# A decoder layer's input projection split into rounded products from its twelfth tile on, with its side work moved

**Profile.** How to read it: one execution, slowest core, us unless ns; L and a number is a source line. 1 busy time by engine, 2 the same in 40 slices (tenths; PEclk the granted TensorE clock), 3 DMA queues, 4 the chain that set the end, 5 groups by cost and what they waited for, 6 DMA issues and landing times.

```text
span 1928.3 us, 34904 instructions
## 1 busy us (share of the span) xinstructions
PE 1811.1 (94%) x14876; PEld 1515.6 (79%) x14876; DVE 622.9 (32%) x1258; ACT 509.9 (26%) x1149; POOL 344.7 (18%) x246
## 2 busy tenths in 40 slices
PE   7999979999698998699999999999999999999997
PEld 4666646666588888456667779999999999999997
DVE  7542546511144444422314434111111111111145
ACT  3212653221144442201114314300330033003311
POOL 1010000000121211000010002333443333333530
PEclk9999989999799998899999989999999999999998
DMA  3110100100322210830013001111111111111202
GB/s 132 50 40 17 34 29 33 33 33 28 56 43 67 39 22 22 326 125 1 20 47 132 1 1 34 45 44 44 51 48 42 46 44 44 44 44 44 87 15 76
DMA packets 52333, 100.20 MB, mean 52 GB/s; under 512 B 7744, under 2 KB 34736, under 8 KB 51952
## 3 DMA queue, kind: packets, MB, share of 16 engines
q1 hardware_dynamic: 51168, 96.25, 15.8%
q0 software_dynamic: 1040, 2.12, 0.4%
HBM read 90.18 MB, written 7.58 MB: 51 GB/s over the span
## 4 chain that ended last, share of the span: by engine, by line
PE 54%; DVE 2%; POOL 2%; ACT 1%; issue 0%; DMA 0%; POOLq 0%; DVEq 0%; ACTq 0%
PE ps L1930 12%; PE ps L1931 12%; PE ps L1932 12%; PE ps L1808 11%; PE ps L1913 1%; PE ps L1778 1%; PE ps L1842 1%; PE ps L1771 1%; PE ps L1787 1%; POOL feat_r L1752 1%; PE ps L1854 0%; PE ps L1866 0%; POOL regH_r L1754 0%; PE ps L1761 0%; DVE feat L2237 0%
## 5 line engine op out<-in xcount | busy, mean ns | idle before, releaser
L1930 PE MATMUL ps<-feat_r,rows_r 128*128 128x352 f32 x1392 | 452.5, 325 | 9.9 <-DVE feat_r L2295 8.1
L379 PE MATMUL ps<-regH,regW 128*128 128x352 f32 x1296 | 395.2, 465 | 2.1 <-DVE regH L773 2.1
L379 PEld LDWEIGHTS ps<-regH,regW 128*128 128x128 f32 x1296 | 248.1, 193 | 140.3 <-issue 8.9
L1932 PE MATMUL ps<-feat_r,regW_r 128*128 128x352 f32 x1080 | 347.8, 322 | 0.0
L1930 PEld LDWEIGHTS ps<-feat_r,rows_r 128*128 128x128 f32 x1392 | 262.8, 189 | 11.5 <-issue 8.9
L1931 PE MATMUL ps<-regH_r,rows_r 128*128 128x352 f32 x768 | 247.1, 322 | 0.0
L1932 PEld LDWEIGHTS ps<-feat_r,regW_r 128*128 128x128 f32 x1080 | 203.9, 189 | 0.0
L1931 PE MATMUL ps<-feat_r,rows_r 128*128 128x352 f32 x624 | 201.4, 323 | 0.0
L2103 ACT ACTIVATE feat<-ps 128x352 f32<-128x352 f32 x96 | 44.5, 464 | 486.8 <-PE ps L1932 486.8
L2295 DVE TENSOR_TENSOR feat_r<-feat,feat_r (+1 forms) x96 | 55.1, 575 | 307.1 <-ACT feat_r L2107 307.1
L1931 PEld LDWEIGHTS ps<-regH_r,rows_r 128*128 128x128 f32 x768 | 144.9, 189 | 0.3 <-issue 0.2
(11 more groups left out here) (431 smaller groups left out, 2574.1 us busy)
## 6 DMA issues: line engine op xcount, KB each, us to landing
regW<-w_ff_in SPq DMA_DIRECT2D x45, 512.0 KB, 3.4
regW<-w_in_in SPq DMA_DIRECT2D x27, 512.0 KB, 3.5
regA<-xT_in SPq DMA_DIRECT2D x6, 1408.0 KB, 15.5
regA<-scr SPq DMA_DIRECT2D x80, 96.0 KB, 3.6
ext<-w_ff_in SPq DMA_DIRECT2D x15, 512.0 KB, 3.4
yT_out<-regA SPq DMA_DIRECT2D x12, 352.0 KB, 2.4
feat<-cv_in SPq DMA_DIRECT2D x8, 512.0 KB, 14.6
regH<-ck_in SPq DMA_DIRECT2D x8, 512.0 KB, 7.6
```

The source lines that it names most:

```text
L379: ins = pe.matmul(bank[:, 0:BW], ring[n % 3][:, k * P:(k + 1) * P], hv[:, k, blk(b)], start=(k == 0), stop=(k == KT - 1))
L1930: pe.matmul(bank[:, 0:BW], hi, rhs_hi(k, b), start=(k == 0), stop=False)
L1932: ins = pe.matmul(bank[:, 0:BW], lo, rhs_hi(k, b), start=False, stop=(k == KT - 1))
```

**Timings so far.**

| What | Value |
| --- | --- |
| Median of three runs | 1929.57 us |
| The profiled execution | 1930.19 us |
| Its span, first to last instruction | 1928.3 us |
| Mean granted TensorE clock (share of full) | 0.966 |
| TensorE matmuls busy | 1811.1 us, 94% |
| VectorE busy | 622.9 us, 32% |
| ScalarE busy | 509.9 us, 26% |
| GpSimd busy | 344.7 us, 18% |
| Landing of a weight tile, from issue | 3.5 us |

**Reference program.**

```python
h = rmsnorm(x, p['norm_mix'])
z = h @ p['w_in']
(d_q, d_k, d_v, d_beta, d_alpha, d_gate,
 l_q, l_k, l_v, l_i, l_f, l_o, s_u) = jnp.split(z, _split_points(), axis=-1)
qkv, new_conv = causal_conv_silu(jnp.concatenate([d_q, d_k, d_v], axis=-1), conv_buf, p['dn_conv_w'])
q = _l2norm(cq); k = _l2norm(ck)          # v is not normalised
beta = jax.nn.sigmoid(d_beta)
g = -jnp.exp(p['dn_a_log']) * jax.nn.softplus(d_alpha + p['dn_dt_bias'])
...
ys, new_re, new_im = s5_ssm(s_u, ...)
zg = jax.nn.gelu(ys)
s5_out = zg * jax.nn.sigmoid(zg @ p['s5_w_glu'] + p['s5_b_glu'])
```

**Modification.**

1. **Split.** From tile 11 on (`FIRST_SPLIT`), `B_` does three rounded matmuls for each of the 8 slices. GpSimd splits the weight tiles (two high buffers in `more`, the low part in place in the ring). The activations are split in place: ScalarE rounds `hv` into `regA` (`HI`, 8 copies for each block, after blocks 9.1, 9.2 and 10.0), VectorE subtracts (`LO`, after each block of tile 10, which still reads `hv` in full).
2. **Silu one block later.** `CV` is VectorE's alone; ScalarE's silu and square (`SI`) follow the eviction of the next tile's first block, no longer ahead of it.
3. **Sums one block apart.** `LS` is cut: blocks 0 and 1 after the next tile's last block, block 2 a block later. The eviction into `ext` waits for the sums block by block.
4. **Gate rows beside S5.** `R` moves from tiles 10 to 19 to tiles 3 to 9, its rows from `regA` to free rows of `zml` and `qkv`; the mask's DMA goes to the head of GpSimd's queue, the rows' six DMAs in SyncE's queue from its end to behind weight 13. Sigmoids of the gated linear unit go to `qkv`; GELU moves by a block, its product by a block.

```diff
-        sig = [regA[:, 6 * T + 352 * k:6 * T + 352 * (k + 1)] for k in range(6)]
+        sig = [qkv[:, 6 + k // NB, blk(k % NB)] for k in range(6)]
-        R6 = regA[0:6, 0:6 * T].rearrange("p (n t) -> p n t", n=6)
+        R6 = [zml[0:6, 10, :], qkv[0:6, 2, :], qkv[0:6, 3, :], qkv[0:6, 4, :], zml[0:6, 11, :], qkv[0:6, 5, :]]
+        FIRST_SPLIT = 11
...
-                 (3, 0): [("u1", 2), ("u1", 3)], (3, 1): [("u1s", 0), ("u1s", 1)], (3, 2): [("u2", 0), ("u2", 1)],
+                 (3, 0): [("u1", 2), ("u1", 3), ("R", 0)], (3, 1): [("u1s", 0), ("u1s", 1)], (3, 2): [("u2", 0), ("u2", 1)],
+                 (4, 0): [("u2", 2), ("u2", 3), ("R", 1)], (4, 1): [("u2s", 0), ("kf", 0)], (4, 2): [("kf", 1)],
+                 (5, 0): [("S", 0, 0), ("S", 0, 1), ("R", 2)], (5, 1): [("S", 1, 0), ("S", 1, 1)], (5, 2): [("S", 2, 0), ("S", 2, 1)],
+                 (6, 0): [("R", 3)],
+                 (7, 0): [("Y", 0, 0), ("Y", 0, 1), ("R", 4)], (7, 1): [("Y", 1, 0), ("Y", 1, 1)], (7, 2): [("Y", 2, 0), ("Y", 2, 1)],
+                 (9, 0): [("yo", 0), ("yo", 1), ("R", 5)], (9, 1): [("yo", 2)], (9, 2): [("yo", 3), ("yos", 0)],
+                 (11, 1): [("GE", 0)], (13, 0): [("gl", 0), ("gl", 1)], (14, 0): [("gl", 2), ("gl", 3)],
+                 (15, 0): [("gl", 4), ("gl", 5)], (15, 1): [("GM", 0)]}
+        for b, at_ in enumerate(((9, 1), (9, 2), (10, 0))):
+            then(*at_, "HI", b)
+            then(10, b, "LO", b)
         for n, (kind, j) in enumerate(TILES):
             if kind == "c":
-                after.setdefault((n, 2), []).append(("CV", j))
-                if 2 <= j < 6:
-                    after.setdefault((n + 1, 1), []).append(("LS", j))
+                then(n, 2, "CV", j)
+                then(n + 1, 0, "SI", j)
+                if j < 6:
+                    then(n + 1, 2, "LS", j, 0, 2)
+                    then(n + 2, 0, "LS", j, 2, 3)
...
+                for n in range(FIRST_SPLIT, NT_IN):                      # GpSimd
+                    i = n - FIRST_SPLIT
+                    pool.wait_ge(sem(f"w{n % 3}"), 16 * (n // 3 + 1))
+                    if i >= 2:
+                        pool.wait_ge(sem("gemm"), 3 * (n - 1))
+                    pool.tensor_tensor(win_hi[i % 2], ring[n % 3], ones[:, 0:1].to_broadcast([P, KT * P]), ALU.mult).then_inc(sem("win_hi"), 1)
+                    pool.wait_ge(sem("win_hi"), i + 1)
+                    pool.tensor_tensor(win_lo[n % 3], ring[n % 3], win_hi[i % 2], ALU.subtract).then_inc(sem("win_lo"), 1)
...
+                    if n >= FIRST_SPLIT:                                  # TensorE, in B_
+                        i = n - FIRST_SPLIT
+                        pe.wait_ge(sem("win_lo"), i + 1)
+                        if i == 0:
+                            pe.wait_ge(sem("in_lo"), (b + 1) * KT)
+                        for k in range(KT):
+                            hi, lo = (w[:, k * P:(k + 1) * P] for w in (win_hi[i % 2], win_lo[n % 3]))
+                            pe.matmul(bank[:, 0:BW], hi, in_hi[:, k, blk(b)], start=(k == 0), stop=False)
+                            pe.matmul(bank[:, 0:BW], hi, in_lo[:, k, blk(b)], start=False, stop=False)
+                            ins = pe.matmul(bank[:, 0:BW], lo, in_hi[:, k, blk(b)], start=False, stop=(k == KT - 1))
...
+                def HI_(b):                                               # ScalarE
+                    act.wait_ge(sem("fp"), at("y1s", 1) + 1)
+                    for k in range(KT):
+                        act.activation(in_hi[:, k, blk(b)], hv[:, k, blk(b)], ACT.Copy).then_inc(sem("in_hi"), 1)
...
-                        act.wait_ge(sem("l2_ps"), min(j, 6) * NB)
+                    if j:
+                        act.wait_ge(sem("l2_ps"), min((j - 1) * NB + b + 1, 6 * NB))
...
+                def LO_(b):                                               # VectorE
+                    dve.wait_ge(sem("gemm"), 3 * FIRST_SPLIT - 2 + b)
+                    dve.wait_ge(sem("in_hi"), (b + 1) * KT)
+                    for k in range(KT):
+                        dve.tensor_tensor(in_lo[:, k, blk(b)], hv[:, k, blk(b)], in_hi[:, k, blk(b)], ALU.subtract).then_inc(sem("in_lo"), 1)
```

More of the change, by code:

```diff
@@ L186, in build @@
         Ysb = regA[:, 0:16 * 136].rearrange("p (g n) -> p g n", g=16)
-        sig = [regA[:, 6 * T + 352 * k:6 * T + 352 * (k + 1)] for k in range(6)]
+        sig = [qkv[:, 6 + k // NB, blk(k % NB)] for k in range(6)]
         w_glu = more[:, 0:512].rearrange("p (n c) -> p n c", n=2)
-        R6 = regA[0:6, 0:6 * T].rearrange("p (n t) -> p n t", n=6)
+        R6 = [zml[0:6, 10, :], qkv[0:6, 2, :], qkv[0:6, 3, :], qkv[0:6, 4, :], zml[0:6, 11, :], qkv[0:6, 5, :]]
+        FIRST_SPLIT = 11
+        in_hi, in_lo = rounded("regA", [P, KT, T], "_ra"), rounded("regH", [P, KT, T], "_ra")
+        more_r = rounded("more", [P, MORE], "_ra")
+        win_hi = [more_r[:, 512 + k * KT * P:512 + (k + 1) * KT * P] for k in range(2)]
+        ring_r = rounded("regW", [P, 3 * KT * P], "_ra")
+        win_lo = [ring_r[:, k * KT * P:(k + 1) * KT * P] for k in range(3)]
         S = Carve(feat[:, 2:11, :].rearrange("p n t -> p (n t)"))
@@ L253, in build, with then @@
         after = {(2, 0): [("bt", 0), ("bt", 1)], (2, 1): [("bt", 2), ("bt", 3)], (2, 2): [("u1", 0), ("u1", 1)],
[9 rows of a table removed]
[9 rows of a table added]
+        def then(n, b, *piece):
+            after.setdefault((n, b), []).append(piece)
+        for b, at_ in enumerate(((9, 1), (9, 2), (10, 0))):
+            then(*at_, "HI", b)
+            then(10, b, "LO", b)
         for n, (kind, j) in enumerate(TILES):
             if kind == "c":
-                after.setdefault((n, 2), []).append(("CV", j))
-                if 2 <= j < 6:
-                    after.setdefault((n + 1, 1), []).append(("LS", j))
+                then(n, 2, "CV", j)
[3 more added lines that the diff above has]
+                    then(n + 2, 0, "LS", j, 2, 3)
         OPENING = [(0, 0), (1, 0), (0, 1), (1, 1), (0, 2), (1, 2)]
@@ L312, in _ @@
                     sp_.dma_start(ring[n % 3], t["w_in"][n]).then_inc(sem(f"w{n % 3}"), 16)
+                    if n == 13:
+                        sp_.wait_ge(sem("r_act"), 12)
+                        sp_.wait_ge(sem("r_dve"), 6)
+                        for q, src in enumerate((rows[0:6, 0, :], rows[32:38, 0, :], rows[64:70, 0, :], rows[96:102, 0, :],
+                                                 rows[0:6, 1, :], R6[5])):
+                            sp_.dma_start(scr[q], src).then_inc(sem("scr_in"), 16)
                     if n == 14:
@@ L509, in LS_ @@
                         pe.wait_ge(sem("root_ready"), NB)
-                    for b in range(NB):
+                    for b in range(b0, b1):
                         i = j * NB + b
@@ L581, in CV_, with LS_ @@
                         act.activation(ext[:, 3:3 + T], qkv[:, j, :], ACT.Square).then_inc(sem("sqr_ready"), 1)
-                def LS_(j):
-                    for b in range(NB):
+                def LS_(j, b0, b1):
+                    for b in range(b0, b1):
                         i = j * NB + b
@@ L646, in _ @@
                 raw, bias, one = rows[:, 1, :], pcol("bias"), pcol("one")[0:6]
-                w1, w2, w3, w4, w5 = (R6[:, k, :] for k in range(1, 6))
-                enext = R6[:, 5, :]
+                w1, w2, w3, w4, w5 = R6[1:6]
+                enext = R6[5]
                 def R_(k):
                     if k == 0:
-                        act.wait_ge(sem("fp"), at("y1s", 1) + 1)
                         act.activation(small[0:6, 2:3], pcol("alog")[0:6], ACT.Exp).then_inc(sem("r_act"), 1)
@@ L677, in R_ @@
                         act.activation(rows[96:102, 1, :], w3, ACT.Exp).then_inc(sem("r_act"), 1)
-                follow({"B": B_, "CV": CV_, "LS": LS_, "bt": bt, "u1": u1, "u1s": u1s, "u2": u2, "u2s": u2s, "kf": kf, "Y": Y_,
+                follow({"B": B_, "SI": SI_, "HI": HI_, "LS": LS_, "bt": bt, "u1": u1, "u1s": u1s, "u2": u2, "u2s": u2s, "kf": kf, "Y": Y_,
                         "y1": y1, "y1s": y1s, "R": R_, "GE": GE_, "gl": gl})
@@ L870, in CV_, with LS_ @@
                             ins.then_inc(sem("conv_ready"), 1)
-                def LS_(j):
+                def LO_(b):
[3 more added lines that the diff above has]
+                        dve.tensor_tensor(in_lo[:, k, blk(b)], hv[:, k, blk(b)], in_hi[:, k, blk(b)], ALU.subtract).then_inc(sem("in_lo"), 1)
+                def LS_(j, b0, b1):
                     dve.wait_ge(sem("silu_ready"), j * 2 + 2)
-                    for b in range(NB):
+                    for b in range(b0, b1):
                         dve.wait_ge(sem("l2_root"), j * NB + b + 1)
@@ L900, in GM_ @@
                         v = u[:, n, :]
-                        dve.tensor_tensor(v, v, regA[:, 6 * T + n * T:6 * T + (n + 1) * T], ALU.mult).then_inc(sem("glu_done"), 1)
-                w1, w2, w3, w4, w5 = (R6[:, k, :] for k in range(1, 6))
```

(4 more changed lines are left out.)

34 lines of the change are left out of this document (21 added, 13 removed), and 7 rows, old and new, of the table after.

**Outcome.** Run time went down by 2.7%.

The changed kernel takes 1877.44 us (median of 4 runs, 1874.03 to 1879.18) against 1929.34 beside it: 0.9727 of the time, 95% interval 0.9709 to 0.9745. That is 51.9 us off; 52 less 1 had been forecast. The profiled execution took 1874.03 us with a span of 1872.2.

What follows compares the result with a forecast made beforehand. TensorE was taken to bound the kernel. Rate 44 plus old stalls 23 less new stalls 15 gives 52 us off 1929.6, so 1878, said as 1879 for semaphores and the like; range 1866 to 1899 us.

Steps and rivals of the forecast that it cites:

- Rate, 44 us: Projection tiles 11 to 26: 48 blocks at 3.82 us instead of 4.74, 0.477 us a triple, 44 us less on TensorE.
- The rival in which the split form runs at no better than fp32's rate: Split tiles: short stalls keep the clock low for a third of the blocks, gain nil, 1930 us; 3%.
- Stalls before, 23 us: Old projection: 17.3 us of TensorE waits ahead of the head sums plus 5.5 of slow running, about 23 us.
- New stalls, 15 us: Projection in the new order, mostly the seam of tiles 9 to 12: TensorE stalls of 15 us against 23.
- low part 1: Tile 11: TensorE wants VectorE's low part of h for block 1 before it is ready, stall 2.1 us.
- square, tile 10: Seam: TensorE reaches tile 10's head sums before convolution and square are done, stall 3.6 us.
- third sum, tile 10: Seam, end of tile 12: TensorE waits at this sum for ScalarE's first root, stall 3.6 us.
- slow clock: End of the seam: TensorE runs at its lower level after stalls, 1.6 us charged; inside the seam absorbed.
- GpSimd beside VectorE: Convolutions of split tiles: VectorE steps wait out GpSimd instructions, the accumulations hit, 3.4 us more on each convolution.
- VectorE becomes the bound: Tiles 10 to 18 and seam: GpSimd's locks, each paid twice, make VectorE late, 1898 us; 18%.
- The seam's stalls don't come: Seam: tables stay loaded or ScalarE's steps overlap more, so 15 us less, 1864 us; 14%.
- The weights come late: Split tiles: GpSimd loses shared access to VectorE, TensorE waits at each tile's first block, 1944 us; 4%.

Runs made afterwards that it cites:

- the later seam: Changed kernel with the split begun at tile 19 instead of 11, rounding and low parts of h moved to tiles 17 and 18: 1887.02 us, 0.9772.
- two small moves: Changed kernel with gate-row piece 5 moved from block 9.0 to 8.1 and GELU from block 11.1 to 12.1: 1869.58 us, 0.9686.
- gate rows 5 alone: Changed kernel with only gate-row piece 5 moved, from block 9.0 to block 8.1: 1876.04 us, 0.9709.
- the run with GELU moved: Changed kernel with only GELU moved, from block 11.1 to block 12.1: 1872.58 us, 0.9687.

**Why the prediction was right.**

*Rate, 44 us.* Right to the hundredth: 0.48 us a triple here, too. The rival in which the split form runs at no better than fp32's rate falls with it; the later seam's 24.1 us for 24 blocks (1.0 each, 0.92 forecast) says the same from times alone, within a few us of scatter.

*Stalls before, 23 us.* The order without the split gains 20 us on the kernel before beside it (1931.3) and 20.7 in the projection's length, with waits of 0.9 and 0.3 us left: 22 of the 23.

*New stalls, 15 us.* The sum was right, and most of its parts:

| place | forecast, us | profiled run | GpSimd a block later | other runs |
|---|---|---|---|---|
| second u2 fill | 1.0 | 0.89 | 0.89 | 0.9 |
| third sum, tile 8 | 2.2 | 2.08 | 2.08 | 2.1 |
| low part 1 | 2.1 | 0 | 1.84 | 1.9 to 2.1 |
| square, tile 10 | 3.6 | 3.03 | 2.98 | 3.0; 1.4 and 1.5 behind slow products |
| third sum, tile 10 | 3.6 | 2.01 | 3.58 | 3.6; 0.81 behind slow products |
| sums in tile 17 | 0.8 | 0.3 | 0 | 0.3 |
| slow clock | 1.6 | 4.9 | 3.3 | |

The column "other runs" is that of the variants which leave the place alone. Waits make 8.3 us in the profiled run where the forecast has 13.3, and the slow clock makes up for it. Behind the 2.08 us wait, blocks 10.1 and 10.2 take 11.23 us for 32 records, 1.6 more than the 9.63 of other runs, and then the low part is on time: TensorE was late by itself. Behind the square, ten products at 0.29 us cost 1.6, and the third sum waits as much less than in other runs; 1.7 more stands at 101.88 us (below). 8.3 + 4.9 = 13.2 against 15.

In the run with GpSimd a block later the clock stays at 1.00 from 215 to 256 us, and there the waits are the forecast ones within 0.6 us. Its stops come 0.90 (small fill, 89.78), 0.88, 0.88 and 0.88 us after those of the changed kernel (88.88, 220.85, 247.76, 256.64). So the two slow stretches inside the changed kernel's seam cost nothing: ScalarE and VectorE set the pace and absorb them, as the prediction has it.

Not as forecast is the place where the clock costs something. The 1.6 us at the seam's end did not come in the profiled run, where the products behind 256.64 start 0.16 us apart (with GpSimd a block later they came, 1.6 us), and 1.7 us near 102 us stood in no term of the sum. That these two are of one size is luck. Of the rest of the difference, 0.5 us lies in tile 17 and some 1.0 at the low part and the square.

*GpSimd beside VectorE.* The size was right: the convolution of tile 12 takes 8.74 us from its first copy (265.87) to silu (274.61), 8.7 forecast. The instruction was wrong: in the changed kernel not the accumulations but two tiny copies wait. The Trainium skill (SBUF — State Buffer, Who interferes with whom) states that a copy, too, may take the port pair that GpSimd shares, that the pair is held for a whole instruction, and that issue order decides who waits. The copies at 265.87 and 267.39, which end with GpSimd's instructions, agree with that. So do the three instructions that are longer with GpSimd a block later (the rounding, the last accumulation, the subtraction): each begins inside one of the other engine and, within 0.2 us, ends its own length (1.89, 1.34, 2.40 us) after that one's end. The accumulations can be hit as the prediction has it, then; here they came after GpSimd was done.

*The rivals.* "VectorE becomes the bound" falls: shifting the lock leaves the time alone, and only GpSimd's share nearly doubled costs 8 us. "The weights come late", the way to a slower kernel, falls: no product waits for them even then. "The seam's stalls don't come" falls by the table, though two small moves take half of them away (1870 us, near its 1864).

*Behind the projection.* Not touched, as forecast: 12.56 us of wait for the next stage's load, 12.4 before, and 1420.8 us from there to the end against 1423.7 (1928.3 less 504.6).

**What to carry to other kernels.**

Price a new form of matmul from a stage of the same trace that already runs it, and price the seam, where the new operands are made, separately, by walking each engine's written order: the rate was exact, and the seam took back a quarter of it. Judge a move by the stops of the engine that it frees, counted from a stop ahead of the edit, and not by the end of one execution: gate rows 5 alone seemed to gain nothing (452.04 against 451.38 us at the next stage), yet the seam's last stop came 2.3 us earlier, and with GELU's 3.7 that is the 6.1 of both together. A removed wait can also come back further on, as that of the small fill did (0.89 us, then 0.91). Charge slow products behind a wait only where TensorE sets the pace afterwards: with the sums of tiles 12 to 16 in their old places I find some 2.7 us behind a pair of waits that summed to 5.1, inside the seam stretches of 1.6 us cost nothing.

**What the runs showed of the hardware.**

- VectorE and GpSimd held each other up for whole instructions. A VectorE copy of 24 elements per partition took 1.40 and 2.37 us instead of 0.18 while GpSimd worked on 1024 elements, and ended with GpSimd's instruction. An accumulation of 1080 elements that began inside a GpSimd rounding took 2.86 us instead of 1.34; a rounding and a subtraction that began inside an accumulation took 2.37 and 3.33 us instead of 1.89 and 2.40.
- The granted clock can fall with no wait right before it. At 98 to 106 us it was 0.79 in the changed kernel, and a fill of 32 small matmuls took 3.59 us instead of 1.93; in the run with old sums for tiles 12 to 16, which has the same instructions up to there, it was 1.00. In every other variant a stretch at 0.50 begins between 102.0 and 104.3 us, in the same fill or behind it (0.79 to 0.89 over 98 to 106 us, as part of it lies later). What sets it was not found.
- The clock does not follow the length of the last wait alone: behind the 2.01 us wait at 256.64 the products of the changed kernel started 0.16 us apart, and so they did behind a wait of 2.96 us in the run with GELU moved; behind the 2.08 us wait at 220.85 two blocks were 1.6 us slow.
